# Weight slots and feed-forward rows at staggered places in the on-chip memory

**Profiler page.** The page is one execution under the profiler, slowest core; times in us unless marked ns, Lnnn a source line. Parts: engine busy times, 40 slices in busy tenths (PEclk is TensorE's granted clock), DMA queues, the critical chain, the costliest instruction groups (busy, mean ns, idle before and its releaser), DMA issues.

```text
span 1389.7 us, 21292 instructions
## 1 busy us (share of the span) xinstructions
PE 1321.6 (95%) x7893; PEld 1116.2 (80%) x7893; DVE 894.5 (64%) x1706; ACT 647.9 (47%) x1023; POOL 332.2 (24%) x227
## 2 busy tenths in 40 slices
PE   5999999999998999999999989999999988899997
PEld 2678888888765888888888757888888877899997
DVE  4567776677687644323455778777777857665573
ACT  4435445444355433223333266555555645654554
POOL 1000000000202654105551030211111301780961
PEclk9999999999999999999999999999999999999999
DMA  9634333325461632334324424433333465456643
GB/s 346 180 128 130 122 124 125 125 88 193 152 212 31 182 99 68 91 106 121 91 68 137 121 91 122 152 91 91 91 93 95 132 203 161 122 166 179 201 135 107
DMA packets 274788, 183.16 MB, mean 132 GB/s; under 512 B 6643, under 2 KB 249107, under 8 KB 274707
## 3 DMA queue, kind: packets, MB, share of 16 engines
q1 hardware_dynamic: 274162, 180.00, 42.8%
q10 hardware_dynamic: 544, 2.10, 0.4%
HBM read 181.03 MB, written 1.05 MB: 131 GB/s over the span
## 4 chain that ended last, share of the span: by engine, by line
PE 80%; DVE 12%; ACT 5%; issue 2%; DMA 1%; POOL 1%; DVEq 0%; ACTq 0%
PE bank L2135 20%; PE bank L2137 20%; PE bank L2136 20%; DVE wl L1341 3%; PE bank L2150 2%; PE bank L2151 2%; PE bank L2152 1%; ACT wh L820 1%; PE bank L2201 1%; DVE conv L1800 1%; PE bank L2721 1%; PE bank L2250 1%; PE bank L2708 1%; PE bank L2707 1%; PE bank L2709 1%
## 5 line engine op out<-in xcount | busy, mean ns | idle before, releaser
L2135 PE MATMUL bank<-hh,wh 128*128 128x512 f32 (+1 forms) x1298 | 461.0, 355 | 10.8 <-DVE wl L1341 5.1
L2137 PE MATMUL bank<-hh,wl 128*128 128x512 f32 (+1 forms) x1298 | 456.4, 352 | 0.0
L2136 PE MATMUL bank<-hl,wh 128*128 128x512 f32 (+1 forms) x1298 | 455.8, 351 | 0.0
L820 ACT ACTIVATE wh<-wraw 128x1024 fp32r<-128x1024 f32 (+2 forms) x265 | 256.4, 985 | 108.4 <-PE bank L2137 97.2
L1341 DVE TENSOR_TENSOR wl<-wraw,wh 128x1024 fp32r<-128x1024 f32 (+2 forms) x187 | 205.7, 1122 | 136.3 <-ACT wh L820 136.3
L2135 PEld LDWEIGHTS bank<-hh,wh 128*128 128x128 f32 x1298 | 247.4, 191 | 45.7 <-DVE wl L1341 7.5
L2137 PEld LDWEIGHTS bank<-hh,wl 128*128 128x128 f32 x1298 | 247.2, 190 | 32.6
L2136 PEld LDWEIGHTS bank<-hl,wh 128*128 128x128 f32 x1298 | 247.6, 191 | 30.3
L1800 DVE SCALAR_TENSOR_TENSOR conv<-bank,pv,conv 128x189 f32<-128x189 f32 (+3 forms) x396 | 173.1, 437 | 131.9 <-ACT conv L1093 103.6
L711 POOL TENSOR_TENSOR wl<-wraw,wh 128x1024 fp32r<-128x1024 f32 x78 | 186.9, 2407 | 174.3 <-ACT wh L820 173.9
L2135 PE MATMUL bank<-fh,wh 128*128 128x512 f32 (+1 forms) x352 | 120.1, 341 | 2.9 <-POOL fl L731 2.7
(11 more groups left out here) (338 smaller groups left out, 1928.8 us busy)
## 6 DMA issues: line engine op xcount, KB each, us to landing
wraw<-in_ffn_w_up SPq DMA_DIRECT2D x88, 512.0 KB, 3.8
araw<-in_ada_w SPq DMA_DIRECT2D x40, 1024.0 KB, 7.3
wraw<-in_mb_w_in SPq DMA_DIRECT2D x48, 512.0 KB, 4.0
wraw<-in_hg_w_in SPq DMA_DIRECT2D x40, 512.0 KB, 3.8
wraw<-in_ffn_w_down SPq DMA_DIRECT2D x32, 512.0 KB, 3.9
wraw<-in_mb_w_out SPq DMA_DIRECT2D x16, 512.0 KB, 4.5
gates<-in_ada_w SPq DMA_DIRECT2D x5, 1024.0 KB, 9.4
wraw<-in_hg_w_out SPq DMA_DIRECT2D x8, 512.0 KB, 4.8
```

What stands on the lines that cost most here:

```text
L820: act.activation(wh[:, n % SLOTS, 0:size], wraw[:, n % SLOTS, 0:size], ACT.Copy).then_inc(w_hi, 1)
L2135: pe.matmul(dst, W, hi(k), start=(k == 0), stop=False, **skip)
L2136: pe.matmul(dst, W, lo(k), start=False, stop=False, **skip)
L2137: ins = pe.matmul(dst, L, hi(k), start=False, stop=(k == nk - 1), **skip)
```

**Starting point.**

| tensor | before | after |
|---|---|---|
| xT, yT, hh, hl, wraw (every row and slot) | 0 | 0 |
| wh and wl, slots 0, 1, 2, 3 | 0, 0, 0, 0 | 0, 32, 64, 96 |
| sq, tmp, rstd | 32 | 32 |
| araw, scc | 64 | 64 |
| fh, row k | 96 | 96 + 16k |
| fl, row k | 96 | 32 + 16k |
| conv, gated, prod, rows_out | 96 | 96 |
| gates, attm, ahl, wtk and others of the mixers | 0 | 0 |
| xf, bf, cf, xtok, btok, wx, hs, wd, ysum of the second mixer | 64 | 64 |

**Reference program.**

```python
def conv_ffn(h, w_up, w_down, conv):
    a, v = jnp.split(h @ w_up, 2, axis=-1)          # 1024 -> 2 x 2816
    return (jax.nn.silu(conv(a)) * v) @ w_down      # 2816 -> 1024

for l in range(DEPTH):                              # DEPTH = 2
    hx, hc = modulate(rmsnorm(x, ...), ...), modulate(rmsnorm(ctx, ...), ...)
    yx, yc = hgrn2_mixer(...) if l == 0 else mamba2_mixer(...)
    x = x + mx[2] * rmsnorm(yx, post_norm[l, 0])    # and ctx, in layer 0
    yx = conv_ffn(modulate(rmsnorm(x, ...), ...), ffn_w_up[l], ffn_w_down[l], ...)
    x = x + mx[5] * rmsnorm(yx, post_norm[l, 1])    # and ctx, in layer 0
```

**Patch.** Four tensors get wider rows, and the scratch in front of everything is cut by 512 bytes, a multiple of 128. The padding is never read or written. The number, the order, the shapes and the waits of the instructions on every engine are what they were; their source lines are two further down.

```diff
@@ -35,6 +35,8 @@
 FH = (12, 10)
 CLAMP = 2.0 ** 62
+WPAD = 8
+FPAD = 4
@@ -156,8 +158,8 @@
     wraw = sb(ctx, "wraw", [P, SLOTS, SUB])
-    wh = sb(ctx, "wh", [P, SLOTS, SUB], F32R)
-    wl = sb(ctx, "wl", [P, SLOTS, SUB], F32R)
+    wh = sb(ctx, "wh", [P, SLOTS, SUB + WPAD], F32R)
+    wl = sb(ctx, "wl", [P, SLOTS, SUB + WPAD], F32R)
@@ -182,8 +184,8 @@
     ff = ExitStack()
-    fh = sb(ff, "fh", [P, FH[0], T], F32R)
-    fl = sb(ff, "fl", [P, FH[0], T], F32R)
+    fh = sb(ff, "fh", [P, FH[0], T + FPAD], F32R)
+    fl = sb(ff, "fl", [P, FH[0], T + FPAD], F32R)
@@ -2753,7 +2755,7 @@
-    nc = _bacc.Bacc("TRN2", target_bir_lowering=False, num_devices=1, dynamic_dma_scratch_size=1024)
+    nc = _bacc.Bacc("TRN2", target_bir_lowering=False, num_devices=1, dynamic_dma_scratch_size=512)
```

**Forecast.** TensorE's pace, matmul start to start, was taken to bound the kernel. Terms +9.8, +1.4, -1.8 and -0.7 (rows of fh and fl) gave +8.7 us; nine tenths, +7.8, on 1389.62 made 1397 us, range 1382 to 1403.

**Effect.** Change in run time: +0.48%.

| | before | after |
|---|---|---|
| median of four runs | 1389.58 us | 1396.18 us (1394.47 to 1398.28) |
| ratio | | 1.0048, 95% interval 1.0033 to 1.0062 |
| span of the profiled execution | 1389.7 us | 1396.6 us |
| 512 columns, hh: matmuls in 100 us | 443, twice | 432, twice |
| 256 columns, hh: matmuls in 35 us | 294 | 301 |

The kernel is 6.6 us slower; 1397 was forecast. Two steps inside the forecast are wrong all the same: how the places repeat, and what the 256-column products gain.

A forecast was written before the change was run, and what follows sets the result against it.

The forecast's parts named there:

- places 64 apart: Weight slots: pace repeats every 64 bytes, so slot 2 acts like slot 0 and only odd slots change pace.
- +9.8: Up products of 512 columns: 1488 matmuls on odd slots each take 6.6 ns longer, +9.8 us.
- +1.4: Up products of 512 columns: 54 even-slot products settle again after an odd one, some 25 ns each, +1.4 us.
- -1.8 us: Products of 256 columns: 912 odd-slot matmuls go from 120.1 to 118.1 ns, -1.8 us.
- +8.7: Whole kernel: sum of the terms for odd slots, resettling, 256 columns and rows of fh and fl, +8.7 us.
- nine tenths: Whole kernel: share of the sum taken to reach the end, since TensorE waits anyway in places, +7.8 us.
- That places do nothing: Rival for all matmuls: moved addresses leave the pace unchanged, 1386 to 1390 us; chance 0.24.
- the spread separates the streams: Rival for odd slots: weight and moving reads meet less, half the surplus goes, -16 us, 1374; chance 0.28.
- A period of 128 with every moved slot off: Rival for weight slots: all three moved slots slow down, +12 us less 2 for 256 columns, 1400; chance 0.15.

The follow-up runs named there:

- e4: Kernel before with scratch cut and a 128-byte gap ahead of wl, no slot staggered, all behind it shifted too: 1396.42 us, ratio 1.0049.
- e6: Kernel before with scratch cut and wh and wl slots 0 to 3 placed 32, 64, 96 and 128 bytes from hh: 1398.95 us beside 1390.88.
- e7: Kernel before with scratch cut and wh and wl slots 0 to 3 placed 256, 384, 512 and 640 bytes from hh: 1398.93 us beside 1390.88.
- e9: Kernel before with scratch cut and a 256-byte gap ahead of wl, no slot staggered: 1390.93 us beside 1390.77, ratio 1.0000.
- e5: Kernel before with scratch cut and fh, fl and the feed-forward tensors behind them 288 bytes on, level with hh: 1387.01 us beside 1390.88, 0.9977.

**Why the prediction was right and wrong.**

**Right.** TensorE's pace is what the time hangs on, and addresses alone change it; the other engines' busy times stayed within 1 us. 1397 against 1396.2. Leaving the settled 226.6 ns costs some 6 ns a matmul at 512 columns, most places off the level gain at 256 (96 and 160 bytes don't), and the rows of fh bring next to nothing. The earlier trace rows carried that. That the sum comes within a microsecond is luck, as the terms below show.

**Wrong: "I take places 64 apart for the same; slot 2 is then what slot 0 is".** The forecast had 437 matmuls in 100 us, odd slots at 233 and even ones at 227 after settling. There are 432. Slot 0, which lies where it lay, lost nearly as much as slot 2, because its wl moved by 128 bytes (e4); and with 64 or 128 bytes of distance 512 columns take 233 ns as with 32 (e6). The period that the runs show is 256 bytes (e7, e9), but for the two patterns at 128. By it fh of the kernel before lies 32 bytes off the weights, not 96, as read in the prediction. I had read 34, 35 and 18 times 6.67 ns as a period of the place; the settled paces do lie on steps of 6.67 ns, but that says nothing of how the place repeats.

**Mis-sized, 512 columns.** The forecast's terms for hh, +9.8 and +1.4, are +11.2 us. The mean pace over the kernel, from all gaps of 200 to 250 ns between two such matmuls, went from 227.6 to 232.1 ns; times 2784 matmuls that is +12.7 us. All four slots pay, but slots 0 and 2 pay only 4.5 and 5 ns once settled (231.1 and 231.8). The +1.4 us for even slots that settle again stood for nothing here, since no even slot is level; the 25 ns a load behind it is borne out by e7, where it is 20.

**Mis-sized, 256 columns.** The forecast had -1.8 us. Mean paces from 120.0 to 117.5 ns (hh, 1632 matmuls) and from 119.7 to 118.1 (z, 384) make -4.6 us. It had taken the pace of fh for the odd slots, which is right to 0.5 ns, and nothing for the even ones; slot 2 settles at 113.3 and slot 0 at 119.1.

The two errors partly cancel: 12.7 - 4.6 - 0.7 (fh at 512 columns, 233.3 to 232.0, 528 matmuls) = +7.4 us, where the forecast had +8.7. With 6.6 us measured, nine tenths of the sum reach the end, as was taken, but that share is a net of two things. Both traces have the same 7893 matmuls in the same order, so they can be laid side by side, gap by gap. Before 440 us the slower pace adds 4.5 us, and only 3.0 of lag are left: the gaps around breaks and in other products, where TensorE waits at times, are 1.6 us shorter in all. From 440 to 810 us the pace adds 4.9 and the lag grows by 5.1. After that the pace takes back 2.5, but the lag falls by 1.2 only. Those 1.3 us are no more than what the lag of e9, a kernel of the same pace, wavers by (from -0.6 to 0.9 us), so their cause isn't shown.

**The rivals.** That places do nothing, with fh's pace a matter of its region, fell with e4 and e5. That the spread separates the streams and gains holds at 256 columns alone, and there for most distances: at 512 none was below 226.7. A period of 128 with every moved slot off (1400) is nearer in its count of slots than the forecast, but 128 itself is off the level, as e4 shows with no slot staggered, and it left out the 256 columns' gain.

**What to carry to other kernels.**

With float32r matmuls back to back on new weights each time, as in this kernel, look at where the weights and the moving operand lie modulo 256 bytes, both for the high and the low part. Of the nine distances tried level (or 16 bytes off) was best at 512 columns and 64 bytes apart at 256, and padding one tensor moves every tensor behind it, so write down the place of each after a change, modulo a number larger than the period that you suspect. Where a count of slots or loads decides a conclusion, fix it at one landmark of the trace and count from there in every run.

**What the runs showed of the hardware that was not expected.**

The pace of TensorE at the full clock changes when addresses alone do: 226.7 to 234.2 ns at 512 columns and 113.3 to 120.3 at 256, with the same instructions and transfers. The settled paces are 17, 18, 34 or 35 times 6.67 ns, or means of a short repeating pattern of gaps (at distance 32, 235 and 232 in turn at 512 columns; 116, 116, 120, 117, 122, 118, 116, 122 at 256). 6.67 ns is the time of 16 columns at 2.4 GHz. What stalls, whether it is the two reads meeting in one part of the memory, was not measured and stays open.

The lowest surplus seen is 6.6 ns over the 106.7 ns of 256 columns. The Trainium skill ("TensorE: Matmul & The Clock Gate", section "Wait — 56ns, not 53.3ns?") has about 2.5 ns; no place tried here reached it.
